# A Griffin-style decoder block on eight cores: the instruction order taken from a rehearsal in time order, and one ring of weight slots

**Profile.** The page is one execution under the profiler, slowest core; times in us unless marked ns, Lnnn a source line. Parts: engine busy times, 40 slices in busy tenths (PEclk is TensorE's granted clock), DMA queues, the critical chain, the costliest instruction groups (busy, mean ns, idle before and its releaser), DMA issues.

```text
span 3921.7 us, 66200 instructions; the slowest of 8 cores (3899.0 to 3921.7 us)
## 1 busy us (share of the span) xinstructions
PE 3598.9 (92%) x19951; PEld 1914.3 (49%) x20326; DVE 2187.4 (56%) x3403; ACT 1984.3 (51%) x2946; POOL 476.3 (12%) x1157
## 2 busy tenths in 40 slices
PE   5876978969999999999999999999999999999999
PEld 2332444444554645545454554545445464544565
DVE  4454554635656566555556655565555646555544
ACT  5652643615636265563636646364563626556222
POOL 1021120110110101001010100101011010100100
PEclk8987989989999999999999999999999999999999
DMA  6548977586584856748476573846648485664774
GB/s 148 120 111 228 240 175 219 155 226 215 158 254 147 241 190 182 233 159 260 156 205 229 169 252 134 261 170 200 235 148 258 147 241 190 182 232 159 233 216 156
DMA packets 363480, 768.16 MB, mean 196 GB/s; under 512 B 183936, under 2 KB 184320, under 8 KB 363136
## 3 DMA queue, kind: packets, MB, share of 16 engines
q1 hardware_dynamic: 352192, 725.79, 58.2%
q0 software_dynamic: 10512, 37.23, 6.1%
q10 hardware_dynamic: 432, 0.88, 0.1%
HBM read 662.60 MB, written 98.57 MB: 194 GB/s over the span
## 4 chain that ended last, share of the span: by engine, by line
PE 69%; DMA 9%; issue 7%; DVE 6%; ACT 5%; SPq 2%; POOL 1%; DVEq 0%; ACTq 0%; POOLq 0%; another core or an unknown queue 0%
PE psum L1489 47%; PE psum L1619 8%; PE psum L1606 5%; DMA xt<-x 4%; DMA xt<-x1scr 3%; PE psum L1536 3%; PE psum L1599 2%; DVE xs L1239 1%; SPq L1038 1%; POOL nst L1427 1%; PE psum L1530 1%; PE psum L1558 1%; PE psum L1547 1%; DVE fa L1265 1%; POOL mixT L1455 0%
## 5 line engine op out<-in xcount | busy, mean ns | idle before, releaser
L1489 PE MATMUL psum<-h2T,wF 128*128 128x512 bf16 x5515 | 1310.5, 381 | 56.5 <-DMA h2T<-xs 24.4
L1489 PE MATMUL psum<-hT,wA 128*128 128x512 bf16 x3861 | 931.1, 382 | 44.1 <-DVE ef L1374 16.1
L1489 PEld LDWEIGHTS psum<-h2T,wF 128*128 128x128 bf16 x5632 | 544.6, 98 | 709.2 <-issue 85.6
L1619 PE MATMUL psum<-wF,act 128*128 128x256 bf16 x5632 | 688.4, 275 | 37.3 <-DVE gbuf L1357 16.4
L1619 PEld LDWEIGHTS psum<-wF,act 128*128 128x128 bf16 x5632 | 555.5, 99 | 194.5 <-issue 46.9
L1489 PEld LDWEIGHTS psum<-hT,wA 128*128 128x128 bf16 x3960 | 382.1, 98 | 490.0 <-issue 68.9
L1193 ACT ACTIVATE ef<-psum,cft 128x512 f32<-128x512 f32 x352 | 272.6, 775 | 666.6 <-PE psum L1489 666.1
L1369 DVE SCALAR_TENSOR_TENSOR ef<-psum,cft,ef 128x512 f32<-128x512 f32 x352 | 263.7, 749 | 402.5 <-ACT ef L1193 400.4
L1082 ACT ACTIVATE xs<-xt 128x1024 bf16<-128x1024 f32 x128 | 135.0, 1055 | 657.9 <-DMA xt<-x 426.3
L1383 DVE TENSOR_TENSOR act<-ef,psum 128x512 bf16<-128x512 f32 x352 | 239.3, 682 | 133.3 <-PE psum L1489 108.1
L1197 ACT ACTIVATE ef<-ef 128x512 f32<-128x512 f32 x352 | 218.7, 628 | 177.4 <-DVE ef L1374 176.1
(11 more groups left out here) (150 smaller groups left out, 3685.2 us busy)
## 6 DMA issues: line engine op xcount, KB each, us to landing
wF<-wscr SPq DMA_DIRECT2D x442, 512.0 KB, 4.7
wA<-wscr SPq DMA_DIRECT2D x378, 512.0 KB, 5.2
xt<-x SPq DMA_DIRECT2D x128, 512.0 KB, 6.4
xt<-x1scr SPq DMA_DIRECT2D x128, 512.0 KB, 5.9
x1scr<-xt SPq DMA_DIRECT2D x64, 512.0 KB, 8.9
y<-xt SPq DMA_DIRECT2D x64, 512.0 KB, 12.3
wF<-wscr SPq DMA_DIRECT2D x56, 384.0 KB, 5.0
wF<-wall POOLq DMA_DIRECT2D x38, 512.0 KB, 9.4
```

What stands on the lines that cost most here:

```text
L1489: inst = h.matmul(bank(*u)[:], lhsT=w[:, kc * stride + c0:kc * stride + c0 + 128], rhs=src[:, kc, :], start=kc == 0, stop=kc == 7)
L1619: inst = h.matmul(ps, lhsT=act[:, c, cut(b)], rhs=w[:, (c % 8) * 256:(c % 8 + 1) * 256], start=c == 0 and b % 2 == 0, stop=c == NFC - 1 an ...
```

**Starting point.**

| what | before |
|---|---|
| time, median of 3 | 3919.47 us (3916.76 to 4339.48) |
| the profiled execution | 3923.26 us, span 3921.7 us on core 6; the 8 cores 3899.0 to 3921.7 us |
| TensorE busy | 3598.9 us, 92% of the span |
| VectorE, ScalarE, GpSimd busy | 56%, 51%, 12% |
| mean granted TensorE clock, by core | 0.969 to 0.974 |
| DMA | 768.16 MB, mean 196 GB/s |
| weights from scratch to an MLP slot, median to landing | 4.7 us (442 of 512 KB) |
| weights cast into an MLP slot, median to landing | 9.4 us (38 of 512 KB) |

**Task.**

```python
D_MODEL, BATCH, SEQ, D_FF, WINDOW = 1024, 8, 8192, 2816, 128
# x: (BATCH, SEQ, D_MODEL) float32
h = rms_norm(x, norm1_g)
cols = h @ w_in                                  # 1024 -> 4864 columns
# A: four heads of 128; forget gate f = lb + (1 - lb) * sigmoid(f_pre), k = 1 - f
#    S_t = diag(f_t) S_{t-1} + k_t v_t^T,  o_t = S_t^T silu(q_t);  o = rms_norm(o) * silu(g)
o_a = hgrn2_branch(q, f, i, g, lb_table, hgrn_out_g)
# B: 8 query heads, 2 key heads of 64, norms of q and k, a window of 128, ALiBi, a sink in the softmax
o_b = swa_sink_attention(aq, ak, av, q_norm_g, k_norm_g, attn_sinks)
mixed = sigmoid(gate_a) * (o_a @ w_branch_a) + sigmoid(gate_b) * (o_b @ w_branch_b)
x = x + mixed @ w_out
h2 = rms_norm(x, norm2_g)
u = h2 @ w_up                                    # 1024 -> 2 * 2816
gate, val = u[..., :D_FF], u[..., D_FF:]
conv = conv_b + sum(conv_w[tap] * shifted(gate, 2 - tap) for tap in range(3))
x = x + (gelu(conv) * val) @ w_down              # 2816 -> 1024
```

**Modification.** The planner no longer places a unit together with all that follows from it. It rehearses the whole program as a queue of events in order of time: each engine and the DMA has a queue of what is asked of it, picks the entry with the lowest asking time (plus a bias by kind), and holds it for an assumed duration; an instruction stands in its engine's order where the rehearsal picked it. ScalarE takes an entry that needs another table only 5 us late, and after 0.8 us of patience, in place of the halves of a period.

TensorE takes the next unit of one of two streams, but only one that is ready. In the first stage these are the attention of tile 0 and that of tile 1, 14 us behind; tile 1 computes all its gates ahead of its blocks. After that they are the attention of all later tiles and the MLP of all tiles, each in one list with no row between; the MLP starts after a fifth of an attention tile and then keeps its share, and neither may be over 10 us ahead.

One ring of 9 weight slots replaces the rings of 4 and 5. Attention may hold 5 (8 in the first stage), the MLP 4. Every piece is now cast once and written at its first use. The first and second row norms, and the second read of the residual, are asked for at other units. In the first stage the six halves of the convolution's buffers serve as further scratch.

```diff
-PERIOD = 14.0
-N_XT, N_WA, N_WF, N_XS, N_FA, N_BA, N_EF = 8, 4, 5, 4, 8, 16, 3
-DN_FROM = 22
+LEAD, SLACK, X1_FROM, XR_AT = 14.0, 10.0, 17, 3
+DUE = ((0.0, 0.0), (0.2, 0.0), (1.2, 1.0))
+HOLD, PATIENCE = 5.0, 0.8
+BIAS_FIRST = -20.0
+NORM_AT, MLP_AT, F_AFTER = (3, 4, 5, 6), (16, 18, 20, 21), ("wb", 0, 0)
+BIAS = dict(kt=-3.0, hT=-3.0, h2T=-3.0, ws=3.0, ys=3.0, x1s=1.0, sT=-1.0, osq=-1.0, eexp=-0.5, Rb=-0.5, sadd=-0.5, sdec=-0.5)
+N_XT, N_W, N_XS, N_FA, N_BA, N_EF = 8, 9, 4, 8, 16, 3
+CAP_A, CAP_F, CAP_FIRST = 5, 4, 8
+DN_FROM = 34
...
+        self.fa = Ring(N_FA + (2 * N_EF if ntile > 1 else 0))
...
-        self.wF = Ring(N_WF)
+        self.w = Ring(N_W)
+        self.held = {"A": 0, "F": 0}
+        self.queueing = {}
...
-    def allowed(self, kind, now, early):
-
-        if early and kind not in ("lg", "aqln", "rdln", "nln") + self.G_SET:
-            return now
-        half = PERIOD / 2
-        if kind in self.E_SET:
-            k, x = divmod(now, PERIOD)
-            return now if 1.35 <= x < half else k * PERIOD + 1.35 if x < 1.35 else (k + 1) * PERIOD + 1.35
-        if kind in self.G_SET:
-            k, x = divmod(now - half, PERIOD)
-            return now if 1.35 <= x < half else k * PERIOD + half + 1.35 if x < 1.35 else (k + 1) * PERIOD + half + 1.35
-        return now
...
+    def pick(self, eng):
+        if self.free[eng] > self.now + 1e-9 or not self.queue[eng]:
+            return
+        q = self.queue[eng]
+        load = 0.0
+        if eng == "act":
+            def rank(e):
+                t = self.TABLES.get(e[2][0])
+                return e[0] + (0.0 if t is None or self.table in t else HOLD), e[1]
+            e = min(q, key=rank)
+            t = self.TABLES.get(e[2][0])
+            if t is not None and self.table not in t:
+                if self.now - e[4] < PATIENCE - 1e-6:
+                    if self.woken != e[4]:
+                        self.woken = e[4]
+                        self.later(e[4] + PATIENCE, "poke", eng)
+                    return
+                self.table = (2 if self.end and ("G", 0, 0) in self.end else 0) if 2 in t else 1
+                load = 1.3
         else:
-            self.eng[eng].append((ready, len(self.eng[eng]), key))
-            self.at[key] = ready
-        self.fin[key] = now + mb + land
-        return self.fin[key]
+            e = min(q, key=lambda e: e[:2])
+        q.remove(e)
+        key, chain = e[2], e[3]
+        long = load + (self.MOVE if eng == "dma" else self.LONG)[key[0]]
+        self.free[eng] = self.now + long
+        self.at[key] = self.now + load
+        if eng == "dma":
+            if key[0] != "wc":
+                self.order["sp"].append(key)
+            self.later(self.now + long + 2.2, "finish", key, chain)
+        else:
+            self.order[eng].append(key)
+            if key[0] == "wc":
+                self.later(self.now + long, "go", chain)
+            else:
+                self.later(self.now + long + 0.16, "finish", key, chain)
+        self.later(self.now + long, "poke", eng)
...
     def a_units(self, t):
-        u = self.head(t)
+        u = []
+        if t < 2:
+            for b in range(NB):
+                u += ([("wu", 0, b)] if t == 0 else []) + [("tr", t, b, 0), ("tr", t, b, 1)]
+        u += [("f", t, h) for h in range(4)] + [("q", t, h) for h in range(4)]
...
+        if t == 1:
+            u += fill
+            fill = []
...
-    def first_units(self):
...
+        return (not self.fills(u) or len(self.bank.free) >= len(self.banks_of(u))) and all(k in self.fin for k in self.load_of.get(u, ())) \
+            and all(n in self.fin for n in self.needs(u))
+
+    def due(self, x):
+
+        for (a0, f0), (a1, f1) in zip(DUE, DUE[1:]):
+            if x < a1:
+                return f0 + (x - a0) / (a1 - a0) * (f1 - f0)
+        return DUE[-1][1] + x - DUE[-1][0]
+
+    def choose(self):
+
+        one, two = self.streams[0]
+        if not one and not two:
+            self.streams.pop(0)
+            self.spent = [0.0, 0.0]
+            if not self.streams:
+                return None
+            one, two = self.streams[0]
+        if len(self.streams) == 2:
+            late = self.spent[0] - LEAD - self.spent[1]
+        else:
+            late = self.due(self.spent[0] / self.full[0]) * self.full[1] - self.spent[1]
+        rank = []
+        for i, s in enumerate((one, two)):
+            if s and self.ready(s[0]):
+                ahead = late if i == 0 else -late
+                if ahead < SLACK or not (two if i == 0 else one):
+                    rank.append((ahead, i))
+        if not rank:
+            return None
+        i = min(rank)[1]
+        u = (one, two)[i].pop(0)
+        self.spent[i] += self.cost(u)
+        return u
+
+    def run_pe(self):
+        while self.free["pe"] <= self.now + 1e-9 and self.streams:
+            u = self.choose()
+            if u is None:
+                return
+            if self.now > self.free["pe"] + 0.05:
+                self.lost.append((round(self.free["pe"], 2), round(self.now - self.free["pe"], 2), u))
+            if self.fills(u):
+                for bk in self.banks_of(u):
+                    self.bank.take(bk)
+            self.order["pe"].append(u)
+            self.start[u] = self.now
+            self.free["pe"] = self.end[u] = self.now + self.cost(u)
+            self.later(self.end[u] + 0.17, "unit", u)
+            self.later(self.end[u], "poke", "pe")
 
     def run(self):
         n = self.ntile
+        self.now, self.tick, self.table, self.woken = 5.0, 0, 0, None
+        self.events, self.await_, self.lost, self.idle = [], {}, [], set()
+        self.queue = {e: [] for e in ("act", "dve", "pool", "dma")}
+        self.free = {e: 5.0 for e in ("act", "dve", "pool", "dma")}
+        self.free["pe"] = 10.0
+        self.streams = [[self.a_units(0), self.a_units(1) if n > 1 else []],
+                        [[u for t in range(2, n) for u in self.a_units(t)], [u for t in range(n) for u in self.f_units(t)]]]
+        self.spent = [0.0, 0.0]
+        self.full = [sum(self.cost(u) for u in self.a_units(2)), sum(self.cost(u) for u in self.f_units(0))]
...
-        now = 6.0
-        rows = [[self.first_units()]] + [[self.a_units(t + 2) if t + 2 < n else [], self.f_units(t)] for t in range(n)]
-        for b in range(NB):
-            self.norm_rows(0, b, 4.0 + 1.2 * b)
-        self.lost = []
-        for row in rows:
-            total = [sum(self.cost(u) for u in s) for s in row]
-            done, pos = [0.0] * len(row), [0] * len(row)
-            while True:
-                open_ = [i for i, s in enumerate(row) if pos[i] < len(s)]
-                if not open_:
-                    break
-                when = {i: self.ready(row[i][pos[i]]) for i in open_}
-                share = {i: (done[i] + 0.5 * self.cost(row[i][pos[i]])) / total[i] for i in open_}
-                i = min(open_, key=lambda j: (max(0.0, when[j] - now - 0.05) + max(0.0, share[j] - 0.06 - min(share.values())) * 60.0, share[j]))
-                u = row[i][pos[i]]
-                for key in self.load_of.get(u, ()):
-                    self.load(key, now)
-                at = max(now, self.ready(u))
-                if at > now + 0.1:
-                    self.lost.append((round(now, 1), round(at - now, 2), u))
-                if self.fills(u):
-                    for bk in self.banks_of(u):
-                        self.bank.take(bk, at)
-                now = at + self.cost(u)
-                self.start[u], self.end[u] = at, now
-                self.eng["pe"].append((at, len(self.eng["pe"]), u))
-                pos[i] += 1
...
-            if c % 3 == 1 and c // 3 < NB:
-                self.dma(self.xt.take(("x1", t, c // 3), e), 1.6, "x1", t, c // 3)
-            if c == NFC - 1:
-                if t + 1 < self.ntile:
-                    for b in range(NB):
-                        self.mlp_rows(t + 1, b, max(e + 2.0 + 8.0 * b, self.fin["x1s", t + 1, b] + 0.2))
...
+        for kind in "AF":
+            self.go(self.fetch(kind))
+        self.later(10.0, "poke", "pe")
+        while self.events:
+            self.now, _, what, args = self.pop()
+            if what == "go":
+                self.go(args[0])
+            elif what == "finish":
+                self.finish(*args)
+            elif what == "unit":
+                self.unit(args[0])
+            for e in ("act", "dve", "pool", "dma"):
+                self.pick(e)
+            self.run_pe()
...
+    def fetch(self, kind):
+
+        if kind == "F":
+            yield "done", F_AFTER
+        for key in self.first[kind]:
+            while self.held[kind] >= (CAP_F if kind == "F" else CAP_FIRST if key[1] < 2 else CAP_A):
+                yield "room", kind
+            self.held[kind] += 1
+            yield "slots", self.w, key
+            self.go(self.bring(*key))
+            if key[1] <= self.keep(key[0]):
+                yield "done", ("issued",) + key
```

(225 more changed lines are left out.)

519 lines of the change are left out of this document (219 added, 300 removed).

**Estimate beforehand.** The prediction took the kernel as bound by TensorE nearly everywhere, with only its idle time and slow clock to win: 3919 - 60 (rows) - 70 (start) = about 3790 us, 8 in 10 between 3710 and 3900.

**Effect.** New time over old: 0.9364, so faster.

The changed kernel takes 3664.66 us against 3918.11 us of the kernel before in the same comparison: ratio 0.9364, interval [0.9338, 0.9389], 253 us saved. The forecast was faster, but its range of 3710 to 3900 us doesn't hold the time.

A forecast was written before the change was run, and what follows sets the result against it.

The forecast's parts named there:

- The forecast for the rows: From 914 to 3686 us, about twelve rows: half of TensorE's 123 us idle time comes back, 60 us.
- The reason given for the rows: Steady waits stand at row edges or misfit engine queues; no row barrier, ready products going ahead and earlier norms win 60 us.
- The forecast for the start: Before 914 us: more slots, lagging tile 1 and single casts return 70 of 191 us idle, the clock's part included.
- the first row norms start earlier: In the steady rows: one of three changes named for the 60 us, with no size of its own.
- The strongest way to the other side: Rehearsed transfer times too short, queues stall behind late weights: twelve rows +84 us, start -70, about 3930 us; within 2%: 0.27.

**Why the prediction was right in direction and wrong in size.**

**The main cause.** The gain is the order of the queues that feed TensorE: VectorE's, ScalarE's, GpSimd's and the DMA's. With TensorE's units in exactly the old order, rows and all, and only those queues as changed (with the ring of slots, the single cast and the earlier asking for row norms), the kernel took 3696.37 us, 0.9422 [0.9369, 0.9474] of the time before, where the whole change took 0.9364. With TensorE's units in a rehearsed order and the other queues placed by the old planner it took 1.0048 [1.0001, 1.0095]. The old placing put an operation whose input came late ahead of ready ones in a queue that keeps its order. VectorE's wait for the row norms' sums of squares was 243.5 us in the 2500 us from 900 to 3400 us before, 23.3 us after; it was 51.5 us with only the queues rehearsed, and 222.5 us with only TensorE's order rehearsed. TensorE's waits for the mixed gates, 31.8 of its 91 us of waits in this stretch, all go back to these norms. What remains to the whole change beyond the queues is about 0.6%.

The parts of the new order need each other. With ScalarE's halves of a period put back, or with the row norms asked for late, the norm wait stayed low (71.0 and 55.9 us), and yet TensorE idled 94 and 84 us in 2500 by new waits. How the gain is shared among the four queues wasn't measured, and neither the early asking nor ScalarE's patience was run in the old planner by itself.

**The forecast for the rows: half of 123 us of idle time comes back, 60 us.** This term was mis-sized; the rows gave some 150 us. Nearly all of the idle time went: from 900 to 3400 us TensorE idled 94 us before and 14 us after, on cores whose records are whole. (The 123 us were read on a core that lacks matmul records; a core with all of them shows 102 us in that stretch.) Busy time fell on top, which the sum left out for the rows: 177.6 ns for a weight load became 173.8 ns, as the granted clock rose from 0.99 to 1.00. The 0.99 is a mean: 14 spells at half of the clock, 51 us together, stand in the 2500 us before, and none after. They explain about half of the 3.8 ns (an estimate: 26 us lost over 13549 loads are 1.9 ns); the rest stays open. A row fell from 233.4 to 221.1 us.

**The reason given for the rows: the waits stand at row edges, or where another engine takes its queue in an order that doesn't fit; without a row barrier, with units that are ready, they go.** The second half of the first clause was right, but it got no price and no cure of its own; the cures that were named for TensorE failed. With the row ends taken out of the old kernel and the MLP set 0.4 of a tile behind, the time stayed: 1.0015 [1.0001, 1.0029]. With TensorE's units in the order that the choice of ready units had found, and all else as before, it stayed too (1.0048). With the row ends put back into the changed kernel, its slots split, its twelve pieces cast twice and its extra scratch gone, 0.9423 [0.9398, 0.9449] was left. So the direction came out right by a part of the change that the forecast hardly weighed. The wait list named the link nearest to TensorE (GpSimd's sum for the last mixed gates, 39.6 us). The next links, in the timeline, were VectorE standing 5.62 us for a norm of another tile, and ScalarE standing 12.53 us for that tile's x. Reading one wait back by those two links would have pointed to an order of queues, not to an edge of a row.

**The forecast for the start: only 70 of the 191 us come back, since DMA is at 0.90 from 300 to 600 us.** Mis-sized too: at 900 us the kernel is 628 loads ahead, about 110 us. The DMA share of 0.90 in one stretch was taken for a ceiling on the start. The stretch ahead of it had DMA at 0.54 and 125 GB/s, and the changed kernel moves 170 GB/s in its first 250 us. From 250 to 574 us it then runs at a DMA share of 1.01 and 237 GB/s, where TensorE still waits 25.2 us for cast weights. None of the parts named for the gain, slots, single cast and a lagging tile 1, carried it: with four slots, twelve pieces cast twice and less scratch 538 of the 628 loads were there, and likewise 538 with TensorE's old interleaving of tiles 0 and 1 beside the new slots and casts. All of them undone together was not run.

**The step "the first row norms start earlier".** Right that it matters, wrong why. With rows and old slots but a rehearsed order, asking late cost some 110 us (3802 and 3809 us against 3687 to 3701 us), by a new wait of 71.7 us for the attention's input, and not by the old ones.

**The strongest way to the other side** was that transfer times in the rehearsal are too short, so that queues stall behind late weights in each row. In the rows after 791 us no wait of TensorE for a transfer is left among its listed waits. The weights' median to landing is 4.9 us after; before it was 4.7 us for the MLP's slots and 5.2 us for attention's.

**Not foreseen:** what ScalarE's halves of a period cost. Putting only them back into the changed kernel lost 148 us of the 253 (0.9742 [0.9718, 0.9765]); TensorE then waits 34.4 us for ScalarE's logarithm of the q and k norms, which it waited for 0.9 us before the change. The halves do load ScalarE's tables less often: 293 times when put back, where the changed kernel loads them 353 times and the kernel before 338 times. Yet switching after 0.8 us of patience is faster here.

**What to carry to other kernels.**

Here a matmul engine at 92% with many small waits on various engines had its cause in the order of the engines that feed it. Before naming a cause, follow a typical wait back two links in the timeline, to the operation that stood at the head of a queue with its input missing; then count how many of the waits go back to it, here 31.8 of 91 us. A planner that steps through time and gives each queue what is ready then was worth more than moving the matmuls: the same matmul order took 0.9422 of the time when only the other queues were placed anew. A busy share near 1 in one stretch isn't a ceiling for a stage when the stretch ahead has half of it free. And where a trace has fewer matmuls than weight loads, what looks idle may be a record that lacks: 113 us on one core were 94 us on another.

**What the runs showed of the hardware.**

VectorE's row norm product of 128x1024 has a mean of 1542 ns before and 1288 ns after, with the same operands. Counted in the records before, 39 of the 128 took 2.08 to 2.22 us. In each of them a sum of GpSimd over 128x512, which takes 1.15 us by itself, had started 0.01 to 0.15 us earlier and ran for at least 1.0 us inside it. The other 89 took about 1.28 us. In one of these such a sum started second, and there it was the one that took longer, 2.13 us. After, the two meet 15 times. In 13 VectorE is first: its product keeps its 1.27 to 1.28 us, and GpSimd's operation over 128x512 takes 1.78 to 2.07 us. In 2 GpSimd is first, and the product takes 1.80 and 1.81 us. So whichever starts second takes longer, by up to 0.94 us. In the rehearsed order the two meet less often, and it is mostly GpSimd that waits, which frees 32.5 us of VectorE (197.3 to 164.8 us).

The Trainium skill says in "SBUF — State Buffer", section "Summary: rules for kernel authors", that of a VectorE operation with two SBUF inputs and a GpSimd operation that reads SBUF the second blocks until the first is done. The 0.80 to 0.94 us that such a product takes longer behind GpSimd, and the 0.6 to 0.9 us of GpSimd behind it, agree with that.

Small gaps go with lost clock as well. From 900 to 3400 us core 3 before shows 14 spells at half of the clock, the lower of its two levels (1.2 and 2.4 GHz): 13 of 3.4 us and one of 6.8 us. 13 of the 14 begin during a wait of TensorE of 1.6 to 2.6 us or within about 2 us after one. One stands behind waits of 2.59 and 0.73 us for the mixed gates that end at 1110.24 and 1111.35 us; here are a stretch that lies mostly in the first of them, still at the full clock, and one that begins just before the end of the second:

```profile
1107.00:1110.00 3.00, 0.48 (x2) 0.10 (x1) 2.40 (x3) 0.00 (x0) 1.18 (x2) 1.00 0.53 171
1111.00:1114.00 3.00, 2.65 (x7) 1.08 (x8) 0.00 (x0) 0.00 (x0) 0.20 (x1) 0.50 1.00 330
```

The rows after, where no wait is longer than 1.0 us, show no such spell.
